# Second layer of a streaming encoder: gates on 128 partitions, prompt preparation a pair earlier, caches double-buffered and new tokens turned whole

## The chip, the cores and the metric

One NeuronCore of a Trainium2 chip runs the whole program. The metric is the device time of one execution in microseconds; several executions are made and their median is given. One further execution is recorded by the profiler, and all trace rows below come from it. Engines are written as in the profile: PE is TensorE (matmul), PEld its weight loads, DVE VectorE, ACT ScalarE, POOL GpSimd, SP SyncE, which only issues transfers here. SP and ACT each have a queue of DMAs.

## What is computed

One step of an encoder with two layers, over 1152 tokens in nine tiles of 128: a prompt of 1024 tokens, and 8 running streams with 16 new tokens each and caches of 512. Layer 1 is an mLSTM mixer and an FFN and is not touched. Layer 2 has 16 heads of width 64 and attends with a forgetting term. The part that matters:

```python
logf = log_sigmoid(f + b_f)                  # per head and token, beside K and V
cum  = cumsum(logf_all, axis=1)              # cache first, then new tokens
s    = einsum('bqhd,bkhd->bhqk', q, k) * B_HD ** -0.5
s    = s + cum_q[..., :, None] - cum_k[..., None, :]
p    = softmax(where(mask, s, -inf))         # causal
o    = einsum('bhqk,bkhd->bqhd', p, v)
```

Products are made from two halves (a value rounded to fp32r, and the rest), so that each needs two or three matmuls.

## The kernel before

The program is a sequence of scopes. Each has a stream of instructions per engine, synchronised by semaphores; each engine runs its stream in order; a barrier over all engines ends a scope. Around the change they are: `linear` for w_kvf, `linear` for w_qg, `fox_gates`, `fox_prompt`, `fox_running`, then `linear` for w_o.

`linear` computes the forget gates at its end (lines 494 to 504) as three thirds of 384 tokens on 16 partitions (one per head). ACT copies them out of PSUM (line 551) and SP stores them with one DMA as [16, 1152] (line 431).

`fox_gates` (lines 1416 to 1503) loads these rows, the bias and the eight caches of log values on SP. On 16 partitions DVE adds the bias (1469), computes the logarithm of the sigmoid with ACT (lines 808 to 825), scans the 1024 prompt tokens (1473), splits the result into two halves for `ncp_d` (1475, 1477), and scans cache and new tokens of each stream, 528 elements, eight times (1481), after PE has transposed the caches (1498) and ACT copied them. It also makes a mask and a parity vector (1487 to 1489).

`fox_prompt` (lines 1513 to 1969) works in eight pairs of heads. The scores of a pair are computed in 24 units: twelve groups (a block of 512 queries against 128 keys) times two heads. Two groups are a batch; `weigh` then multiplies four units of probabilities with v. Into this stream PE fits, in an order written out by hand in `AHEAD_OF_GROUP`, work for the next pair:

- `prep`, parts 0 to 3: four transposes of k or q, copied by ACT (`high`, 1825) and subtracted by DVE (`low`, 1890). Parts 0 and 1 are the first 512 tokens of k and q, parts 2 and 3 the rest. Before, parts 0 and 1 stand in group 0, parts 2 and 3 in group 1.
- `maximum`, twelve pieces for each of two heads: a matmul of the high halves (1724) whose row maximum DVE takes (1898). Before: four in each of groups 2 to 7.
- `turn_max`, one per head, in groups 6 and 8: the maxima become a row (1732), which ACT copies (1832) and SP puts into qx (1626).

These share three banks of PSUM. The operands kx, ky, qx, qy have two slots, pair j uses slot j % 2; kq, into which k and q are loaded, is single. Two extra rows of kx hold the two halves of the negated cumulative sum; SP loads them from DRAM (1612), and the first maximum of a pair waits for them:

```python
if n == 0:
    pe.wait_ge(high_done, PREP * (j + 1))
    pe.wait_ge(nc_loaded, 32 * (j + 1))
```

SP's order for pair j (lines 1630 to 1638) is: `load_kq(j+1)`, which waits until all four parts of pair j are transposed; `spread_halves(j)`, which waits until ACT has copied them and issues four copies of 256 KB between partitions; `place_max(j, 0)` and `place_max(j, 1)`, one row of maxima each; `load(j+1)`, two extra rows of kx and v. ACT also issues the load of the first cache of k, `run_k` (1867). POOL adds up the probabilities (1654) and zeroes rows of qx. At the end of each pair DVE splits one stream's cumulative sum (1936, 1938).

`fox_running` (lines 1975 to 2246) handles one stream after another, in a hardware loop over pairs of streams whose first and last passes are peeled. Per stream: PE transposes k of the next stream (2069) between the two halves of the scores (2092 to 2097), transposes the probabilities (2105, 2107) and the next stream's new k and q (2080), and multiplies with v (2120, 2123). k is in a single buffer, so SP waits for its last transpose before it loads the next one (2021); v has two slots. The cumulative sum enters the scores as one matmul over 48 partitions (high half, gap, low half).

Of the kernel before, what the change touches and what calls it, by code (L numbers as in the profile page):

```python
# [11 lines left out]
P = 128  # L12
# [351 lines left out]
def linear(nc, g, xth, xtl, tag, w, segments, gates=None, **source):  # L364
# [5 lines left out]
    with Scope(nc, tag) as s:  # L370
# [21 lines left out]
        if gates:  # L392
            g_col, g_n, g_dst = gates
# [3 lines left out]
            g_psum = [s.ps(f"g{i}", [P, THIRD]) for i in range(3)]  # L397

# [10 lines left out]
        with nc.Block() as block:  # L409

            @block.sync
            def _(sp):
                if normed:
                    sp.dma_start(gain_small[:, :], normed[0][1].to_broadcast((P, B_HD))).then_inc(gain_loaded, 16)
# [13 lines left out]
                if gates:  # L428
                    sp.dma_start(g_raw[:, :, :], wv[:, :, g_col:g_col + g_n]).then_inc(g_loaded, 16)
                    wait(sp, g_copied, 3)  # L430
                    sp.dma_start(g_dst, g_out[:, 0:T_ALL]).then_inc(g_stored, 16)
                    wait(sp, g_stored, 16)
# [74 lines left out]
            def _(act):  # L507
# [40 lines left out]
                if gates:  # L548
                    for j in range(3):
                        act.wait_ge(g_ready, j + 1)  # L550
                        act.activation(g_out[:, j * THIRD:(j + 1) * THIRD], g_psum[j][0:g_n, :], ACT.Copy).then_inc(g_copied, 1)
# [864 lines left out]
def fox_gates(nc, g, gates_d, b_f, cache_logf, logf_prompt, logf_sample, ncp_d):  # L1416
    with Scope(nc, "fgates") as s:
        lf, u, w, lw, ones = (s.sb(n, [B_H, T_ALL]) for n in ("lf", "u", "w", "lw", "ones"))
        bias, cached = s.sb("bias", [B_H, 1]), s.sb("cached", [P, DEC_BATCH, PAST_T, B_H])
        lall, ncd, ncp = s.sb("lall", [B_H, DEC_BATCH, DK]), g.ncd, s.sb("ncp", [B_H, SEQ])  # L1420
        ncs, ncp_split = s.sb("ncs", [B_H, 2, SEQ], fp32r), s.sem("ncp_split")
        out, wide = g.logf_out, s.sb("wide", [P, DEC_BATCH, DEC_SEQ])
        loaded, filled, made, own_made, abs_done, exp_done, sum_done, ln_done, lf_done, out_turned, out_copied, turned, copied, cum_done, stored, chain_sem, wide_made = (
            s.sem(n) for n in ("loaded", "filled", "made", "own_made", "abs", "exp", "sum", "ln", "lf_done", "out_turned", "out_copied",
                               "turned", "copied", "cum_done", "stored", "chain", "wide"))
        banks = [s.ps(f"turn{i}", [P, CB]) for i in range(2)]
        outp = s.ps("outp", [P, NT, B_H])
        with nc.Block() as block:

            @block.sync  # L1430
            def _(sp):
                sp.dma_start(lf[:, :], gates_d).then_inc(loaded, 16)
                sp.dma_start(bias[:, :], b_f.rearrange("(h o) -> h o", o=1)).then_inc(loaded, 16)
                for k in range(DEC_BATCH):
                    sp.dma_start(cached[:, k], cache_logf[k].rearrange("(t p) h -> p t h", p=P)).then_inc(loaded, 16)
                sp.wait_ge(ncp_split, 2)
                sp.dma_start(ncp_d, f32(ncs[:, :, :])).then_inc(stored, 16)
                sp.wait_ge(out_copied, 1)
                sp.dma_start(logf_prompt[0].rearrange("(t p) h -> p t h", p=P), out[:, 0:NP, :]).then_inc(g.late_stored, 16)
                sp.dma_start(logf_sample.rearrange("s t h -> (s t) h"), out[:, NP, :]).then_inc(g.late_stored, 16)  # L1440
                sp.wait_ge(stored, 16)

            @block.gpsimd
            def _(pool):
                pool.memset(ones[:, :], 1.0).then_inc(filled, 1)
                pool.memset(g.own[:, :], 1.0).then_inc(filled, 1)
                pool.memset(wide[:, :, :], 0.0).then_inc(filled, 1)
                pool.wait_ge(filled, 3)
# [9 lines left out]
            @block.scalar  # L1458
            def _(act):
                log_sigmoid_act(act, u[:, :], (w[:, :], lw[:, :]), (abs_done, 1), exp_done, (sum_done, 1), ln_done)  # L1460
                for k in range(DEC_BATCH):
                    act.wait_ge(turned, k + 1)
                    act.activation(lall[:, k, 0:PAST], banks[k % 2][0:B_H, :], ACT.Copy).then_inc(copied, 1)

            @block.vector
            def _(dve):
                c = Chain(dve, chain_sem)
                dve.wait_ge(loaded, 16 * (2 + DEC_BATCH))
                c.link(dve.tensor_scalar(lf[:, :], lf[:, :], bias[:, :], None, ALU.add))
                log_sigmoid_dve(dve, c, lf[:, :], u[:, :], w[:, :], lw[:, :], abs_done, exp_done, sum_done, ln_done)  # L1470
                dve.sem_inc(lf_done, 1)
                dve.wait_ge(filled, 3)
                dve.tensor_tensor_scan(ncp[:, :], ones[:, 0:SEQ], lf[:, 0:SEQ], 0.0, ALU.mult, ALU.subtract).then_inc(cum_done, 1)
                dve.wait_ge(cum_done, 1)
                dve.tensor_copy(ncs[:, 0, :], ncp[:, :]).then_inc(ncp_split, 1)
                dve.wait_ge(ncp_split, 1)
                dve.tensor_tensor(ncs[:, 1, :], ncp[:, :], f32(ncs[:, 0, :]), ALU.subtract).then_inc(ncp_split, 1)
                c.link(dve.tensor_copy(lall[:, :, PAST:DK], lf[:, SEQ:T_ALL].rearrange("h (s t) -> h s t", t=DEC_SEQ)))
                for k in range(DEC_BATCH):
                    dve.wait_ge(copied, k + 1)  # L1480
# [876 lines left out]
```

## Time and profile before

| | us |
|---|---|
| median of three runs | 3707.41 |
| lowest, highest | 3703.96, 3712.02 |
| the profiled execution, device time | 3702.33 |
| span of its trace, first to last instruction | 3700.9 |
| mean granted TensorE clock, share of full speed | 0.919 |

A row of a timeline has start, duration, engine, line, operation, output<-inputs, shapes and count; in brackets the idle time before it and what ended it. Consecutive equal instructions are merged. A row of the waits has who waited for what: total us, times, longest us. PEclk is the granted clock as a share of 2.4 GHz.

### The profile page before, as it was taken

The page shows a single profiled execution, that of the slowest core. Times are in us where ns is not written, and L with a number is a line of the kernel's source. Part 1 is how long each engine was busy: PE and PEld are TensorE (multiplying, and loading weights), DVE is VectorE, ACT ScalarE, POOL GpSimd, SP SyncE. Part 2 cuts the span into 40 slices and gives each one's busy share as a digit, 9 for nine tenths or more (in the row PEclk, how much of TensorE's full clock was granted, in tenths as well). Part 3 has the DMA queues.
Part 4 walks back from the last instruction along what each step waited for, and adds up shares of the span by engine and source line. Part 5 has one row for each costly group of instructions (what it writes and reads, how often), then busy time and mean ns, then how long its engine had stood idle before and what let it go on. Part 6 is the DMA issues. An engine that isn't in the chain of part 4 may idle for free. (4 is left out here: it accounts for less than half of the span.)

```text
span 3700.9 us, 44090 instructions
## 1 busy us (share of the span) xinstructions
PE 3307.5 (89%) x17420; PEld 2844.9 (77%) x17420; DVE 1265.9 (34%) x1953; ACT 630.6 (17%) x1255; POOL 1207.5 (33%) x690
## 2 busy tenths in 40 slices
PE   7996696579999999997989948887868999999999
PEld 6885574468999999986867836665556899999998
DVE  3001333733323332336216155552333422332233
ACT  3111121211000000002112114443311100000000
POOL 5330121532333234304323115563042233323430
PEclk9998556789999999998989969998878999999999
DMA  4220312411111111102212123324641111111111
GB/s 148 89 84 30 80 63 56 156 43 35 57 45 34 34 51 45 40 1 86 86 64 88 63 60 93 92 64 147 232 151 40 35 57 45 34 34 55 46 36 52
DMA packets 177300, 254.41 MB, mean 69 GB/s; under 512 B 33684, under 2 KB 114840, under 8 KB 177160
## 3 DMA queue, kind: packets, MB, share of 16 engines
q1 hardware_dynamic: 140808, 183.45, 16.0%
q10 hardware_dynamic: 34448, 64.01, 4.9%
q0 software_dynamic: 1920, 5.24, 0.5%
q8 instruction: 85, 1.39, 0.2%
q14 instruction: 39, 0.32, 0.0%
HBM read 194.23 MB, written 50.44 MB: 66 GB/s over the span
## 5 line engine op out<-in xcount | busy, mean ns | idle before, releaser
L799 DVE TENSOR_TENSOR g_x<-ffn_y,g_x 128x512 f32<-128x512 f32 x396 | 273.9, 692 | 419.4 <-PE ffn_y L726 419.4
L791 DVE TENSOR_TENSOR ffn_hid<-ffn_up,ffn_hid 128x384 f32<-128x384 f32 x132 | 73.6, 558 | 706.3 <-PE ffn_up L705 706.3
L724 PE MATMUL ffn_y<-ffn_down_h,ffn_hid_h 128*128 128x512 f32 x792 | 308.2, 389 | 4.2 <-issue 4.2
L726 PE MATMUL ffn_y<-ffn_down_h,ffn_hid_l 128*128 128x512 f32 x792 | 308.5, 390 | 0.0
L725 PE MATMUL ffn_y<-ffn_down_l,ffn_hid_h 128*128 128x512 f32 x792 | 308.5, 389 | 0.0
L61 POOL TENSOR_TENSOR ffn_down_h<-ffn_raw_a,g_one 128x2048 fp32r<-128x2048 f32 x22 | 80.2, 3647 | 646.9 <-PE ffn_y L726 646.9
L760 ACT ACTIVATE ffn_hid_h<-ffn_hid 128x384 fp32r<-128x384 f32 x132 | 69.5, 527 | 996.7 <-DVE ffn_hid L791 996.7
L61 POOL TENSOR_TENSOR ffn_gate_h<-ffn_raw_a,g_one 128x1024 fp32r<-128x1024 f32 x44 | 88.7, 2015 | 330.1 <-DMA ffn_raw_a<-in_w_gu_dram 247.5
L703 PE MATMUL ffn_gate<-A_xth,ffn_gate_h 128*128 128x384 f32 x528 | 178.1, 337 | 7.1 <-DVE A_xtl L328 7.1
L703 PE MATMUL ffn_gate<-B_xth,ffn_gate_h 128*128 128x384 f32 x528 | 177.9, 337 | 6.9 <-DVE B_xtl L328 6.9
L1654 POOL TENSOR_TENSOR fprompt_acc<-fprompt_acc,fprompt_prob 128x512 f32<-128x512 f32 (+3 forms) x160 | 151.6, 948 | 90.5 <-ACT fprompt_prob L1841 75.0
L490 PE MATMUL w_in_y<-w_in_wh,A_xth 128*128 128x512 f32 x432 | 170.4, 394 | 8.3 <-POOL w_in_wl L447 8.3
L705 PE MATMUL ffn_gate<-A_xtl,ffn_gate_h 128*128 128x384 f32 x528 | 177.1, 336 | 0.0
L705 PE MATMUL ffn_gate<-B_xtl,ffn_gate_h 128*128 128x384 f32 x528 | 177.1, 335 | 0.0
L704 PE MATMUL ffn_gate<-B_xth,ffn_gate_l 128*128 128x384 f32 x528 | 177.1, 335 | 0.0
L704 PE MATMUL ffn_gate<-A_xth,ffn_gate_l 128*128 128x384 f32 x528 | 177.1, 335 | 0.0
L705 PE MATMUL ffn_up<-B_xtl,ffn_up_h 128*128 128x384 f32 x528 | 176.5, 334 | 0.0
L705 PE MATMUL ffn_up<-A_xtl,ffn_up_h 128*128 128x384 f32 x528 | 176.5, 334 | 0.0
L703 PE MATMUL ffn_up<-A_xth,ffn_up_h 128*128 128x384 f32 x528 | 176.5, 334 | 0.0
L703 PE MATMUL ffn_up<-B_xth,ffn_up_h 128*128 128x384 f32 x528 | 176.5, 334 | 0.0
L704 PE MATMUL ffn_up<-A_xth,ffn_up_l 128*128 128x384 f32 x528 | 176.4, 334 | 0.0
L704 PE MATMUL ffn_up<-B_xth,ffn_up_l 128*128 128x384 f32 x528 | 176.4, 334 | 0.0
(462 smaller groups left out, 7762.1 us busy)
## 6 DMA issues: line engine op xcount, KB each, us to landing
ffn_raw_b<-in_w_gu_dram SPq DMA_DIRECT2D x22, 1024.0 KB
ffn_raw_a<-in_w_down_dram SPq DMA_DIRECT2D x22, 1024.0 KB
ffn_raw_a<-in_w_gu_dram SPq DMA_DIRECT2D x20, 1024.0 KB, 5.2
frun_v<-in_cache_v_dram SPq DMA_DIRECT2D x8, 2048.0 KB, 10.0
B_run_k<-in_cache_k_dram SPq DMA_DIRECT2D x7, 2048.0 KB
qkvo<-w_in_stage ACTq DMA_DIRECT2D x54, 256.0 KB, 2.0
w_in_raw<-in_w_in_a_dram SPq DMA_DIRECT2D x24, 512.0 KB, 3.6
out_dram<-w_kvf_stage ACTq DMA_DIRECT2D x36, 256.0 KB, 2.0
```

What stands on the lines that cost most here:

```text
L61: return pool.tensor_tensor(out, in_, ones, ALU.mult)
L490: pe.matmul(psum[bank][:, :], xth[:, k, xs], wh[:, par, k], start=(k == 0), stop=False)
L703: pe.matmul(banks[j][:, :], h[:, f, k], xth[:, k, thirds[j]], start=(k == 0), stop=False)
L704: pe.matmul(banks[j][:, :], l[:, f, k], xth[:, k, thirds[j]], start=False, stop=False)
L705: ins = pe.matmul(banks[j][:, :], h[:, f, k], xtl[:, k, thirds[j]], start=False, stop=(k == KC - 1))
L724: pe.matmul(yp[c][:, :], hh[:, f, ts], dh[:, f, cs], start=(f == 0), stop=False)
L725: pe.matmul(yp[c][:, :], hh[:, f, ts], dl[:, f, cs], start=False, stop=False)
L726: ins = pe.matmul(yp[c][:, :], hl[:, f, ts], dh[:, f, cs], start=False, stop=(f == FG - 1))
L760: act.activation(hh[:, f, thirds[j]], hid[:, thirds[j]], ACT.Copy).then_inc(hid_high, 1)
L791: dve.tensor_tensor(hid[:, thirds[j]], up[j][:, :], hid[:, thirds[j]], ALU.mult).then_inc(prod_done, 1)
L799: dve.tensor_tensor(xs, yp[c][:, :], xs, ALU.add).then_inc(added, 1)
L1654: pool.tensor_tensor(to, to, new, ALU.add).then_inc(summed, 1)
```

## The change

**Gates.** `linear` takes the forget gates' bias and adds it in ACT's three copies (Identity with a bias in place of Copy); the rows are stored with two DMAs, prompt and streams apart. `fox_gates` works on 128 partitions of 144 elements: partition h*8+c has chunk c of the prompt of head h (128 tokens), and partition k*16+h has the 16 new tokens of stream k. One scan gives the sum within a chunk; a product with a matrix of ones below the diagonal in each head's block gives the sum of the earlier chunks. The caches are loaded by ACT's queue, laid out so that one group of four transposes turns all eight, and one scan of 512 and one of 16 replace the eight. The halves go to `ncp_d`, now laid out (2, 16, 1024), and to `g.cum_h` and `g.cum_l`.

```diff
+                sp.dma_start(lf[:, 0:P], gates_p.rearrange("h (c n) -> (h c) n", n=P)).then_inc(loaded, 16)
                 for k in range(DEC_BATCH):
-                    sp.dma_start(cached[:, k], cache_logf[k].rearrange("(t p) h -> p t h", p=P)).then_inc(loaded, 16)
+                    sp.dma_start(lf[k * B_H:(k + 1) * B_H, P:W], gates_s[:, k * NEW:(k + 1) * NEW]).then_inc(loaded, 16)
+                for l in range(2):
+                    sp.wait_ge(split, l + 1)
+                    sp.dma_start(ncp_d[l].rearrange("h (c n) -> (h c) n", n=P), f32(halves[:, l, :])).then_inc(stored, 16)
...
+                dve.tensor_tensor_scan(cum[:, :], ones[:, 0:P], lf[:, 0:P], 0.0, ALU.mult, ALU.subtract).then_inc(scanned, 1)
+                dve.wait_ge(prefix_ready, 1)
+                c.link(dve.tensor_copy(before[:, :], before_p[:, 0:1]))
+                c.link(dve.tensor_scalar(cum[:, :], cum[:, :], before[:, :], None, ALU.add))
...
+                dve.tensor_tensor_scan(cached_cum[:, 0:PAST], one_row[:, :], cached_p[:, :], 0.0, ALU.mult, ALU.subtract).then_inc(scanned, 1)
...
+                pe.matmul(before_p[:, 0:1], earlier[:, :, :].rearrange("p h c -> p (h c)"), cum[:, P - 1:P], start=True, stop=True).then_inc(prefix_ready, 1)
```

**Prompt.** Parts 0 to 2 of `prep` move to the last three groups, for the pair after the next one; part 3 is in group 0, and the maxima, two to four a group, begin in group 0 too. Before the first pair everything of pair 0 is done in the order prep, maxima, turn_max; then come four scores and parts 0 to 2 of pair 1. SP issues `load(j)` after `spread_halves(j)`.

```diff
+    FIRST_PARTS = PREP - 1
+    MAXIMA = [(e, n) for e in range(2) for n in range(NPC)]
+    AHEAD_OF_GROUP = {0: [(1, ("prep", FIRST_PARTS))]}
+    taken = 0
+    for n, count in enumerate((2, 3, 3, 3, 3, 3, 3, 4)):
+        AHEAD_OF_GROUP.setdefault(n, []).extend((1, ("max", e, i)) for e, i in MAXIMA[taken:taken + count])
+        taken += count
+    AHEAD_OF_GROUP[6].append((1, ("turn_max", 0)))
+    AHEAD_OF_GROUP[8] = [(1, ("turn_max", 1))]
+    for n in range(FIRST_PARTS):
+        AHEAD_OF_GROUP[NG - FIRST_PARTS + n] = [(2, ("prep", n))]
...
                     if j + 1 < B_PAIRS:
                         load_kq(j + 1)
                     spread_halves(j)
+                    if j:
+                        load(j)
                     place_max(j, 0)
                     place_max(j, 1)
-                    if j + 1 < B_PAIRS:
-                        load(j + 1)
...
+                    pe.wait_ge(high_done, PREP * j + (2 if qt < QT else PREP))
                     if n == 0:
-                        pe.wait_ge(high_done, PREP * (j + 1))
                         pe.wait_ge(nc_loaded, 32 * (j + 1))
```

DVE no longer splits a stream at the end of each pair; `select_heads` is one copy of the identity into `g.cum_sel`, [128, 16, 128].

**Running streams.** k gets a second buffer, and SP loads k of stream i when stream i-2 is turned. All new k and q (128 tokens) are loaded at once, turned before the first stream in four groups of four transposes, and copied by DVE: two copies of k, sixteen of q (64 partitions, 128 elements each). The hardware loop is unrolled. The cumulative sum enters with high and low halves apart, over 128 partitions:

```diff
-                        if not below(i, 1):
-
-                            wait(sp, turned, i * B_PAIRS)
-                            sp.dma_start(k[:, :, :], kc[i]).then_inc(k_loaded, 16)
-                        if not below(i, 1):
-                            wait(sp, small_turned, 2 * i)
-                        sp.dma_start(small[:, 0], kn_d[i]).then_inc(kn_loaded, 16)
-                        sp.dma_start(small[:, 1], qn_d[i]).then_inc(qn_loaded, 16)
+                        if not below(i, SLOTS):
+
+                            wait(sp, turned, (i - 1) * B_PAIRS)
+                        if not below(i, 1):
+                            sp.dma_start(k[slot][:, :, :], kc[i]).then_inc(k_loaded[slot], 16)
...
-                    pe.matmul(ps[:, 0:PAST], g.cum_sel[:, e, :], g.cum_hl[:, i, 0:PAST], start=False, stop=True)
-                    pe.matmul(ps[:, CB:CB + NS], g.cum_sel[:, e, :], g.cum_hl[:, i, PAST:DK], start=False, stop=True).then_inc(scores_ready, 1)
+                    heads = g.cum_sel[:, 2 * i + e, :]
+                    pe.matmul(ps[:, 0:PAST], heads, g.cum_h[:, 0:PAST], start=False, stop=False)
+                    pe.matmul(ps[:, 0:PAST], heads, g.cum_l[:, 0:PAST], start=False, stop=True)
+                    pe.matmul(ps[:, CB:CB + NS], heads, g.cum_h[:, PAST:DK], start=False, stop=False)
+                    pe.matmul(ps[:, CB:CB + NS], heads, g.cum_l[:, PAST:DK], start=False, stop=True).then_inc(scores_ready, 1)
```

## Rows read from the trace of the kernel before

**Rows 1.** The head of the page

```profile
span 3700.9 us, 44090 instructions
...
PE 3307.5 (89%) x17420; PEld 2844.9 (77%) x17420; DVE 1265.9 (34%) x1953; ACT 630.6 (17%) x1255; POOL 1207.5 (33%) x690
```

**Rows 2.** Busy time by stretch: stretch, length, engines' busy us, PEclk, DMA share, GB/s

```profile
2154.70:2195.20 40.50, 7.66 (x41) 4.18 (x41) 30.14 (x24) 9.25 (x12) 1.91 (x6) 0.54 0.12 14
...
2229.00:2543.90 314.90, 276.51 (x1619) 193.51 (x1618) 162.77 (x320) 131.72 (x277) 189.44 (x213) 0.97 0.29 77
2543.90:2560.40 16.50, 9.53 (x68) 7.04 (x68) 1.44 (x4) 5.06 (x9) 0.29 (x1) 0.71 0.92 310
2560.40:2669.50 109.10, 91.60 (x1075) 65.27 (x1076) 34.72 (x108) 35.99 (x79) 9.44 (x17) 0.87 0.72 246
```

**Rows 3.** Timelines of the gate stage, DVE, and ACT's second table load

```profile
2161.72 0.81 DVE L1469 TENSOR_SCALAR fgates_lf<-fgates_lf,fgates_bias 16x1152 f32<-16x1152 f32 x1 [103.81 <-DMA fgates_cached<-in_cache_logf_dram]
...
2165.12 1.28 ACT L812 ACT_TABLE_LOAD   x1
...
2167.68 7.34 DVE L822 RECIPROCAL fgates_w<-fgates_w 16x1152 f32<-16x1152 f32 x1 [0.42 <-ACT fgates_lw L812]
...
2179.31 2.28 DVE L1473 TENSOR_TENSOR_SCAN fgates_ncp<-fgates_ones,fgates_lf 16x1024 f32<-16x1024 f32 x1
...
2193.31 0.29 DVE L1488 TENSOR_TENSOR fgates_wide<-fgates_wide,B_own 128x128 f32<-128x128 f32 x1
2193.63 0.37 DVE L1489 TENSOR_REDUCE B_mask_new<-fgates_wide 128x16 f32<-128x128 f32 x1
```

**Rows 4.** Waits of PE in the prompt attention, 2229 to 2538

```profile
PE fprompt_turn L1724 <- DVE fprompt_mx L1898: 13.0, 26, 1.3
PE fprompt_turn L1709 <- DVE fprompt_ky L1890: 9.0, 7, 1.3
...
PE fprompt_turn L1724 <- DVE fprompt_qy L1890: 2.5, 7, 0.4
```

**Rows 5.** Timeline of SP, one pair of the prompt attention

```profile
2316.22 0.40 SPq L1604 DMA_DIRECT2D fprompt_kq<-out_dram  x1
...
2318.00 0.60 SPq L1621 DMA_DIRECT2D fprompt_ky<-fprompt_kx  x1
...
2321.80 0.60 SPq L1622 DMA_DIRECT2D fprompt_qy<-fprompt_qx  x1
...
2344.06 0.73 SPq L1612 DMA_DIRECT2D fprompt_kx<-neg_cum_prompt  x2
```

**Rows 6.** Busy time by stretch, same pair; the last two columns are DMA share, GB/s

```profile
2317.00:2318.00 1.00, 1.00 (x7) 0.38 (x4) 0.99 (x2) 0.96 (x2) 0.00 (x0) 1.00 0.38 109
...
2326.00:2327.00 1.00, 1.00 (x11) 1.00 (x11) 0.21 (x1) 0.13 (x1) 1.00 (x2) 1.00 0.08 29
```

**Rows 7.** Timelines of SP and PE, rows of maxima of the first pair

```profile
2222.06 4.97 SPq L1626 DMA_DIRECT2D fprompt_qx<-fprompt_mrow  x2
...
2228.47 0.77 PE L1746 MATMUL fprompt_scores<-fprompt_qx,fprompt_kx 128*128 128x512 f32 x1 [1.38 <-DMA fprompt_qx<-fprompt_mrow]
```

**Rows 8.** The loads of vn in the running streams, from issue

```profile
DMA to landing us min/median/max: 8.4/9.7/13.2
```

**Rows 9.** Waits of PE in the running streams, 2560 to 2700

```profile
PE frun_turn L2069 <- DMA B_run_k<-in_cache_k_dram: 17.5, 7, 5.7
```

**Rows 10.** Busy time by stretch, behind the longest of these waits; PEclk is third last

```profile
2562.00:2564.00 2.00, 2.00 (x10) 1.43 (x9) 0.00 (x0) 1.74 (x5) 0.00 (x0) 0.50 1.01 403
```

**Rows 11.** Timeline of PE in one running stream

```profile
2582.40 0.50 PE L2096 MATMUL frun_scores<-B_cum_hl,B_cum_sel 48*128 48x512 f32 x1
2582.74 0.17 PE L2097 MATMUL frun_scores<-B_cum_hl,B_cum_sel 48*128 48x16 f32 x1
...
2586.82 0.63 PE L2105 MATMUL frun_pturn<-g_ident,frun_prob 128*128 128x128 f32 x4 [0.35 <-DVE frun_ptn L2221]
...
2589.81 1.08 PE L2120 MATMUL frun_o_psum<-frun_v,frun_pt 128*32 128x128 f32 x32 [0.28 <-DVE frun_o L2232]
```

**Rows 12.** Timeline of DVE, queries of the first stream

```profile
2551.82 0.61 DVE L2201 COPY frun_qb<-frun_small_p 64x128 f32<-64x128 f32 x2 [13.91 <-PE frun_small_p L2080]
```

More of the change, by code:

```diff
@@ L412, in _ @@
             def _(sp):
+                if gates and g_bias is not None:
+                    sp.dma_start(g_add[:, :], g_bias.rearrange("(h o) -> h o", o=1)).then_inc(g_add_loaded, 16)
                 if normed:
@@ L1408, in _, with fox_gates @@
                         dve.tensor_tensor(cv, bank, cv, ALU.add).then_inc(c_done, 1)
-def fox_gates(nc, g, gates_d, b_f, cache_logf, logf_prompt, logf_sample, ncp_d):
+def fox_gates(nc, g, gates_p, gates_s, cache_logf, logf_prompt, logf_sample, ncp_d):
+    NEW = DEC_SEQ
+    W = P + NEW
     with Scope(nc, "fgates") as s:
[L1418 to L1427, printed above, removed]
+        lf, u, w, lw, ones = (s.sb(n, [P, W]) for n in ("lf", "u", "w", "lw", "ones"))
+        one_row = s.sb("one_row", [P, PAST])
+        cached = s.sb("cached", [P, PAST_T, DEC_BATCH, B_H])
+        cum, before, cached_cum = s.sb("cum", [P, P]), s.sb("before", [P, 1]), s.sb("cached_cum", [P, DK])
+        earlier = s.sb("earlier", [P, B_H, DEC_BATCH])
+        halves = s.sb("halves", [P, 2, P], fp32r)
+        wide = s.sb("wide", [P, DEC_BATCH, DEC_SEQ])
+        (loaded, cached_loaded, filled, made, own_made, abs_done, exp_done, sum_done, ln_done, lf_done, out_turned, out_copied, turned, scanned,
+         prefix_ready, split, stored, chain_sem) = (
+            s.sem(n) for n in ("loaded", "cached_loaded", "filled", "made", "own_made", "abs", "exp", "sum", "ln", "lf_done", "out_turned", "out_copied",
+                               "turned", "scanned", "prefix_ready", "split", "stored", "chain"))
+        cached_p, out_p, new_p, before_p = s.ps("cached_p", [P, CB]), s.ps("out_p", [P, P]), s.ps("new_p", [P, P]), s.ps("before_p", [P, CB])
         with nc.Block() as block:
@@ L1474, in _ @@
[L1474 to L1480, printed above, removed]
-                    dve.tensor_tensor_scan(ncd[:, k, :], ones[:, 0:DK], lall[:, k, :], 0.0, ALU.mult, ALU.subtract).then_inc(cum_done, 1)
@@ L1953, in _ @@
                 dve.wait_ge(made, 4)
-                for n in range(NG):
-                    fill(0, n)
+                fill(BEFORE)
+                fill(START)
                 for j in range(B_PAIRS):
@@ L2029, in load @@
                         sp.dma_start(vn[:, slot], vn_d[i]).then_inc(vn_loaded[slot], 16)
+                sp.dma_start(small[:, 0], kn_all).then_inc(kn_loaded, 16)
+                sp.dma_start(small[:, 1], qn_all).then_inc(qn_loaded, 16)
                 wait(sp, g.late_stored, 16 * 2)
-                run(sp, DEC_BATCH // SLOTS, load)
+                for i2 in range(DEC_BATCH // SLOTS):
+                    load(i2)
             @block.gpsimd
             def _(pool):
-                pool.memset(qb[:, :, :], 0.0).then_inc(filled, 1)
+                pool.memset(qb[:, :, :, :], 0.0).then_inc(filled, 1)
                 def store(i):
```

258 lines of the change are left out of this document (125 added, 133 removed).

## Prediction

> **What bounds the kernel now.** I first read the head of the page [rows 1]: TensorE is busy for 89% of the span, but the projections and the two FFNs, which the change leaves alone, hold most of that. So the busy time by stretch came next [rows 2]. The change touches three stretches. The gate stage, 40.5 us, keeps TensorE busy for 7.7 us and VectorE for 30.1: it is one VectorE chain. The prompt attention, 314.9 us from its first scores, has TensorE busy for 276.5 at a granted clock of 0.97: TensorE sets it, with 38 us of gaps. The running streams, 109.1 us for six of the eight, have TensorE busy for 91.6 at clock 0.87 and the DMA engines at 0.72.
>
> **Gate stage.** The timeline of VectorE [rows 3] starts at 2161.7, 7 us after the stage, when ten loads have landed. Nearly everything then goes by elements per partition: the reciprocal takes 7.34 us for 1152, the prompt scan, which starts at 2179.3, 2.28 for 1024 (2.2 ns each), and eight cache scans of 528 follow. The chain runs to 2194.0. After the change, 144 elements lie on each of 128 partitions. The start stays: nine gate loads on SP instead of ten, the eight cache loads beside them on ACT, which is free until the exponential. Then, scaled by elements with a 128-wide operation at 0.29 [rows 3]: five elementwise operations 1.5, exponential and logarithm about 0.3 each, the second table load 1.28 (it stays, [rows 3]), reciprocal 0.92+0.1, and 0.2 at each of four hand-overs. That is 4.9 us, where the old chain took 17.6 (2161.7 to 2179.3). Prompt scan 0.4; the product that adds up earlier chunks, its copy and its addition 1.2; the two halves 0.4; two output copies 0.5; one scan of 512 and one of 16, 1.3; splitting 528 elements 1.1; mask and parity as now 0.8. Together 5.7, so VectorE ends near 2172.3 instead of 2194.0: **-21.7**. Two stores of the prefix instead of one lie beside this; at 2.1 us each from issue [rows 7] they land by 2171.5. In the projection before, the bias load is hidden (it is due 200 us later), the bias is added in copies that exist, and one more store is issued before the end: **+0.4**. If Identity forced a table load, 1.3 more [rows 3]. No row shows Identity; I count nothing and keep 1.3 for the range. The Trainium skill (ScalarE: Activation LUTs, Table sets) says cheap functions, identity among them, are in every set; by that the count of nothing holds. Sum **-21.3**, between -24 and -17.
>
> **Prompt attention.** TensorE's waits there [rows 4] are 13.0 us on the maxima's reductions, 9.0 and 2.5 on preparation. Two or three maxima a group, and three preparations in three different groups, take most of the 24.5 away. ACT's two copies a part now stand between exponentials in the last groups, so I take **-20**, between 0 and -24.5. The selector copy (once, about 2 us) replaces a memset, four casts and eight splits on VectorE, which is busy for 163 of 315 us [rows 2]: hidden.
>
> The order of SP is what costs. Follow one pair: [rows 5] show SP at 2316.22, just after the last transpose of the preparation, issuing the loads of the next k and q (1 MB together), at 2318.00 to 2322.40 four copies of halves (1 MB, waiting for ACT's copies), and only at 2344.06 the two rows of the negated cumulative sum (kx from neg_cum_prompt). Before, that was early enough: those rows are for the next pair, whose first maximum comes two groups into it. After the change load(j) stands behind load_kq(j+1) and spread_halves(j), both of which wait for the last preparation part of pair j; and that part is now in group 0, with maximum(j, 0, 0), which waits for nc_loaded, right behind it on TensorE. So TensorE stands from the end of the transposes until SP has issued two loads and four copies and the small rows have landed behind 2 MB of its own queue. By [rows 5] the rows would be issued at 2322.4 and 2322.8; by [rows 6] the DMA engines work from 2317 until shortly after 2326. With about 1 us for completion: 2326.9, that is 10.8 us after 2316.1. That small transfers share the fate of the large one issued ahead of them is seen at the vn loads, 64 KB each right behind 2 MB of v: they land 9.7 us after issue in the median [rows 8]. Ends: a small transfer in an empty queue took 2.1 us (issued at 2226.35, the second of [rows 7], used at 2228.47); with four copies at 0.6 each and no backlog the stall would be 1.9 + 2.4 + 0.4 + 2.1 = 6.8; with 2.1 after the queue has emptied 12.3. I take 10.8, as the queue is seen full. No other TensorE work can be slipped in, as everything else is behind the waiting matmul.
>
> There are seven such stalls. In the first, the 2 MB load of run_k shares the engines (it would take 6.8 us at the 310 GB/s of [rows 2]): I add 3. In the last there is no k and q load: 8. Sum 13.8 + 5 x 10.8 + 8 = **+75.8**, between 48 and 90. The granted clock: after the wait of 5.7 us that ended at 2560.4 it was still 0.50 in 2562 to 2564 (1.2 instead of 2.4 GHz) [rows 10], 4 us at half pace, 2 lost. Seven times, with a little less in the first: **+13**, between 0 and 20. The opening order puts both turn_max behind all maxima, so the first scores wait for their row: **+0.8**, up to 3. Prompt: **+69.6**.
>
> The Trainium skill (DMA: Bandwidth & Descriptors, Why a DMA increments its semaphore by 16 and not by 1) says that a transfer over two partitions runs on two engines. By that rule it would wait for those two rings alone, and if these empty early the stall is what issue allows. As a mechanism of this kernel: second row issued at 2322.8, plus 2.1, is 8.8 after 2316.1, so 7 x 2.0 = 14 us less in all. The mean share of sixteen engines in [rows 6] can't exclude it; it is rival B.
>
> **Running streams.** TensorE waits for a cache load seven times, 17.5 us, 5.7 of it before the first [rows 9]; a second buffer removes the six others, -11.8: 2 MB are then issued a whole stream ahead. With these waits go the stretches at clock 0.5 behind them, -6. Added: per half a second product with the cumulative sum and a second small one. [rows 11] show 0.34 from one to the next, so 16 x 0.34 = +5.4. The transposes of the new k and q between the p transposes (0.67) were cover for VectorE: TensorE waited 0.35 and 0.28 behind them [rows 11], and without them waits for the same VectorE operations. That gives nothing. Turning k at once after scores puts ACT's exponential between its copies: 0.3 x 7 = +2. At the start, four rounds of transposes and copies replace two. The queries cost 16 copies of 64 partitions at 0.3 [rows 12], 4.8, plus the new k, twice 0.7 as an estimate for 512 elements, and the transposes: first scores at 2560 instead of 2552.6, k of stream 1 turned from 2562.7 instead of 2560.4: +2.3, as the wait for the load is then over. Unrolling: counted as nothing, no row prices the loop. Sum **-8.1**, between -36 (the streams at the DMA's pace of 10.4 us for 4.2 MB) and +3.
>
> **The sum** is -21.3 + 69.6 - 8.1 = +40.2 on the 3702.3 us of the profiled execution (span 3700.9, 1.4 around it), 3742.5. The median of the runs, 3707.4, lies 5.1 above that execution, so against it **3747**. Of one measurement of this kernel 0.2%, 7.4 us, can be told from no change.
>
> **Rivals.** A (other side): the maximum does not stall, because the wait for nc_loaded is met when TensorE gets there. Place: the first maximum of group 0. Price: without stalls and their clock the sum is -48.6, so 3659; the point from which it decides is 7 us of stall and clock per pair (48.6/7). For it: no wait of this kind is in the trace now. Against it: even an empty queue gives 6.8, plus clock. Chance 0.08. B: the rows land as soon as issue allows, 8.8 instead of 10.8: 3733, 0.20. C: the running streams reach the DMA's pace, 28 less: 3719; for it the DMA share 0.72, against it TensorE's 91.6 busy of 109.1; 0.07. D: ACT or the full queue delays the copies further, 12.3 a pair and none of the smoothing: 3778; 0.10. My forecast 0.55. That the change doesn't do what it says is not open: the order is written out.
>
> **Numbers.** The range takes B, C and part of D, with the bounds of the gate stage: 3708 to 3778. It is wide because the stall is multiplied by seven. Faster by over 0.2% (under 3700): A and a corner of B with C, 0.10. Within 0.2%: C with B, 0.08. Slower 0.82.
>
> **What would show it.** In the changed trace: PE fprompt_turn (the first maximum) waiting for a DMA of kx from neg_cum_prompt seven times, 8 to 13 us each; clock 0.5 after each; the waits on reductions mostly gone. Gate stage near 19 us. No wait for cache k after the first stream, intervals of some 15.5 us. If the first is missing, the forecast is wrong by its main term.

## The result and the profile after

The changed kernel takes **3730.01 us** in the median of four runs (3727.16 to 3736.64). The kernel before, run beside it, takes 3708.51 (3703.96 to 3712.02). The ratio is 1.0061, with a 95% interval from 1.0043 to 1.0079: slower by 0.6%. Forecast were 3747 and slower, with a range from 3708 to 3778. The profiled execution took 3727.16, its span 3725.7.

Where the 24.8 us between the two spans come from, by stage (each stage from its first instruction to that of the next):

| stage | before | after | difference | forecast |
|---|---|---|---|---|
| projection ahead, to the gate stage | 2154.7 | 2155.6 | +0.9 | +0.4 |
| gate stage | 40.5 | 17.8 | -22.7 | -21.7 |
| prompt attention | 348.7 | 414.5 | +65.8 | +69.6 |
| running streams, to the first transpose of w_o | 174.7 | 153.3 | -21.4 | -8.1 |
| the rest, untouched | | | +2.2 | 0 |

Three stages moved, two of them by some 22 us down, and the prompt attention gave back more than both. The first row says nothing: with the same changed projection the gate stage starts anywhere from 2123.4 to 2160.2 in the traces below. Busy time by stretch of the changed kernel (stretch, length, engines' busy time, then PEclk, DMA share, GB/s), which answers to [rows 2]:

```profile
2155.60:2173.40 17.80, 2.23 (x8) 1.34 (x8) 7.94 (x21) 3.21 (x4) 2.49 (x11) 0.50 0.24 32
2206.30:2588.00 381.70, 286.47 (x1620) 203.80 (x1621) 150.32 (x299) 131.06 (x278) 190.56 (x213) 0.84 0.24 63
2604.50:2700.00 95.50, 81.33 (x1049) 58.37 (x1042) 32.12 (x98) 35.72 (x78) 9.43 (x17) 0.98 0.79 286
```

TensorE's granted clock fell from 0.97 to 0.84 in the prompt attention and rose from 0.87 to 0.98 in the streams. VectorE's 30.1 us in the gate stage became 7.9. Its timeline there, which answers to [rows 3]:

```profile
2161.61 0.31 DVE L827 SCALAR_TENSOR_TENSOR fgates_u<-fgates_lf 128x144 f32<-128x144 f32 x1 [102.81 <-DMA fgates_lf<-fox_gates_running]
...
2164.02 1.05 DVE L833 RECIPROCAL fgates_w<-fgates_w 128x144 f32<-128x144 f32 x1 [1.13 <-ACT fgates_lw L823]
...
2166.24 0.42 DVE L1494 TENSOR_TENSOR_SCAN fgates_cum<-fgates_ones,fgates_lf 128x128 f32<-128x128 f32 x1
...
2168.73 1.20 DVE L1506 TENSOR_TENSOR_SCAN fgates_cached_cum<-fgates_one_row,fgates_cached_p 128x512 f32<-128x512 f32 x1
...
2171.99 0.37 DVE L1516 TENSOR_REDUCE B_mask_new<-fgates_wide 128x16 f32<-128x128 f32 x1
```

The chain starts where it did and ends at 2172.4, forecast 2172.3. In the prompt attention, TensorE's waits (total, times, longest), which answer to [rows 4]:

```profile
PE fprompt_turn L1759 <- issue: 64.6, 6, 12.0
PE fprompt_turn L1759 <- DMA fprompt_kx<-neg_cum_prompt: 14.5, 1, 14.5
...
PE fprompt_turn L1759 <- DVE fprompt_o L1952: 2.9, 7, 0.4
PE fprompt_turn L1759 <- DVE fprompt_mx L1931: 2.5, 7, 0.4
```

That is seven waits of the first maximum, 79.1 us; only the first is put down to the DMA by name. "issue" means that the profile found no releaser, but the timelines of SP and PE over one of the six show what the engine was waiting for:

```profile
2312.92 0.60 PE L1744 MATMUL fprompt_turn<-g_ident,fprompt_kq 128*128 128x128 f32 x4
...
2313.55 0.39 SPq L1639 DMA_DIRECT2D fprompt_kq<-out_dram  x1
2313.99 0.58 SPq L1640 DMA_DIRECT2D fprompt_kq<-fox_q  x1
2314.78 0.98 SPq L1656 DMA_DIRECT2D fprompt_ky<-fprompt_kx  x1
...
2317.50 1.35 SPq L1657 DMA_DIRECT2D fprompt_qy<-fprompt_qx  x1
2318.90 1.63 SPq L1647 DMA_DIRECT2D fprompt_kx<-neg_cum_prompt  x2
...
2324.47 0.45 PE L1759 MATMUL fprompt_turn<-fprompt_kx,fprompt_qx 128*128 128x128 f32 x1 [10.95 <-issue]
```

SP needs 7.0 us from the last transpose (2313.5) to the end of the second row's issue (2320.5); the row frees TensorE 3.9 us later. By the same timeline the five stalls in the middle last 10.8 to 12.0 us and the last one 8.5. In [rows 5] the same issue stood at 2344, long after the copies, where nobody waited for it.

### The profile page after: what moved, and what is told of

The parts are those of the page before. It is cut to its first block and busy times, and to the rows that moved or that the text cites. A ratio compares the mean times of both kernels' runs of the same rounds, so it can differ in the third digit from the quotient of the medians.

```text
span 3725.7 us, 43698 instructions
## 1 busy us (share of the span) xinstructions
PE 3296.1 (88%) x17307; PEld 2842.5 (76%) x17307; DVE 1227.5 (33%) x1931; ACT 619.9 (17%) x1239; POOL 1210.6 (32%) x694
```

## Experiments

Stage times are of the profiled execution of each kernel. Totals of different sittings are not compared with each other: the kernel before itself had medians of 3709.4, 3710.0 and 3685.6 in the three sittings, since the untouched stages vary, while its prompt stage did not (348.8 in a later kernel with that stage untouched).

**1. The two rows ahead of everything else on SP.**

```
+                load_sums(0)
                 load(0)
                 for j in range(B_PAIRS):
+                    if j:
+                        load_sums(j)
                     if j + 1 < B_PAIRS:
                         load_kq(j + 1)
                     spread_halves(j)
                     if j:
                         load(j)
```

(load_sums(j) is the wait and the two transfers into kx, taken out of load(j).)

> Prompt attention only: SP issues the two rows of the negated cumulative sum of pair j before the k and q of pair j+1; all else as in the changed kernel. My theory (the maximum waits only because these rows stand behind two loads and four copies on SP and behind 2 MB of its queue): the seven stalls of the first maximum, 79 us together in the changed kernel, go to under 1 us each, and the granted clock over the prompt stage rises from 0.84 to about 0.97. Time 3730 - 79 - 12 = 3639 us, below both kernels. Rival 1 (the clock was not lost to the stalls but to what ran ahead of the stage): stalls gone, clock still 0.84 to 0.88, time about 3651. Rival 2 (something else is late right behind: the halves' copies or the exponential): a new wait of 3 to 7 us per pair at the second maximum or the first scores, time 3665 to 3700.

Measured: 3651.1 us (3640.98 to 3666.17), ratio to the kernel before 0.985 (0.978 to 0.993): faster than both. The prompt attention takes 343.4 us, 71.1 less than in the changed kernel. The waits there, and the stage by stretch:

```profile
PE fprompt_turn L1765 <- DVE fprompt_qy L1929: 6.3, 7, 1.2
PE fprompt_turn L1765 <- DVE fprompt_o L1958: 5.5, 12, 1.2
PE fprompt_turn L1765 <- DVE fprompt_mx L1937: 2.5, 7, 0.4
```

```profile
2209.80:2514.20 304.40, 285.39 (x1619) 201.41 (x1619) 148.85 (x298) 131.24 (x279) 189.79 (x211) 0.92 0.30 78
```

The seven stalls are gone, so they were the order of SP's issues. But the stage lies only 5 us under the one of before: the clock stands at 0.92, not at 0.97. The time is that of rival 1 of the expectation, but neither account is whole. The clock lies between its 0.84 to 0.88 and the theory's 0.97, and new short waits (the first two rows above) stand where the stalls were. Between the opening and the last sums the clock falls to 1.2 GHz eight times. Four times that is in or close behind a wait of 1.2 us for VectorE, four times there is hardly any wait ahead (0.4 us or less in the last 4 us). One place of each kind, by stretch, then the second on TensorE's timeline:

```profile
2297.00:2299.00 2.00, 0.79 (x9) 0.68 (x7) 1.50 (x3) 0.98 (x3) 0.91 (x2) 1.00 0.72 217
2299.00:2301.00 2.00, 2.00 (x7) 1.47 (x9) 1.66 (x4) 0.00 (x0) 0.00 (x0) 0.51 1.20 306
...
2331.00:2333.00 2.00, 2.00 (x21) 2.00 (x20) 1.41 (x3) 1.90 (x5) 1.71 (x3) 1.00 0.00 0
2333.00:2335.00 2.00, 2.00 (x13) 2.00 (x12) 1.09 (x3) 0.00 (x0) 1.15 (x2) 0.54 0.00 0
```

```profile
2331.37 1.89 PE L1813 MATMUL fprompt_turn<-g_one,fprompt_acc 128*128 128x1 f32 x16
2333.12 1.07 PE L1819 MATMUL fprompt_o_turn<-g_ident,fprompt_os 128*128 128x128 f32 x4
```

Here TensorE is busy throughout; right ahead of the fall it did sixteen one-column products, and the transposes of the output were beginning. In the kernel before the clock falls three times in this part of the stage, each time behind these sums too.

**2. The prompt attention in the order of before, gates and streams changed.** AHEAD_OF_GROUP, the calls of fill and the place of load(j + 1) are those of before:

```
-    AHEAD_OF_GROUP = {0: [(1, ("prep", FIRST_PARTS))]}
-    (maxima 2, 3, 3, 3, 3, 3, 3, 4 a group, parts 0 to 2 in the last three groups)
+    AHEAD_OF_GROUP = {0: [("prep", 0), ("prep", 1)], 1: [("prep", 2), ("prep", 3)]}
+    for i in range(6):
+        AHEAD_OF_GROUP[2 + i] = [("max", i // 3, 4 * (i % 3) + n) for n in range(4)]
```

> Gate stage and running streams of the changed kernel, the prompt attention in its order of before. My theory (the three stretches add up independently): 3708.5 - 22.7 (gates) - 21.4 (streams) + 2 (rest) = 3666 us, with the first scores of the prompt stage to its end at about 345 to 349 us and the six intervals of the running streams' k turns at 14.8 us each. Rival (the streams were quick in the changed kernel because the prompt stage ahead of them ran at a low clock and left room; their true gain is the 8.1 that I had forecast): clock near 0.87 to 0.92 in the streams, intervals of 16 to 17 us, time about 3679.

Measured: 3661.87 us (3649.39 to 3670.6), ratio 0.988 (0.980 to 0.996). Prompt attention 347.8, streams 156.8 with 14.8 us from one stream to the next, at clock 0.98. The stages add up as the theory said (3666), and the streams keep their gain without a slow prompt stage ahead of them: its rival is out. The stretch and the waits beside those of the first experiment:

```profile
2206.60:2515.40 308.80, 276.28 (x1616) 193.66 (x1616) 146.90 (x297) 132.62 (x279) 188.38 (x211) 0.97 0.28 77
```

```profile
PE fprompt_turn L1750 <- DVE fprompt_mx L1924: 13.0, 26, 1.3
PE fprompt_turn L1735 <- DVE fprompt_ky L1916: 9.0, 7, 1.3
```

TensorE is idle for 32.5 us here and for 19.0 in experiment 1, so the spread order saves 13.5 of waiting. But it is busy for 276.3 here and 285.4 there, with the same matmuls: 9.1 more, at clock 0.92 instead of 0.97. Of the saving 4.4 us are left. How firm that is, kernels with the same prompt order show: the spread order with timely rows took 343.4, 342.3 and 340.9 us (here and in experiments 7 and 8; busy 285.4, 283.2 and 281.6), the order of before 348.7, 347.8 and 348.8 (busy 276.8, 276.3 and 277.0). In the mean the spread order is worth 6.2 us, with 6.7 more busy time.

**3 and 4. Where the rows stand in the queues.** In one kernel SP issues the two rows behind the k and q loads (1 MB) and ahead of the four copies; in the other ACT issues them on its own queue behind its last copy of the part:

```
                     if j + 1 < B_PAIRS:
                         load_kq(j + 1)
+                    if j:
+                        load_sums(j)
                     spread_halves(j)
```

> As the changed kernel, but SP issues the two rows after the k and q loads of the next pair and before the four copies of halves. My theory (a small transfer lands only when what its own queue holds ahead of it has landed): rows issued 1 to 2 us after the last transpose, behind 1 MB, so a stall of 5 to 6.5 us instead of 10.8 to 11.3 per pair; 7 x 5 = 35 us less, and little of the clock back: about 3695 us, 3685 to 3700. Rival (the issue path alone decides, rows land 2.1 us after issue): stall 3.3 to 3.9, about 3680.

```
+                            if j and item[1] == PREP - 1:
+                                sums_by_act(j)
```

> As the changed kernel, but the two rows are issued on ACT's own queue, right behind ACT's last copy of the preparation, while SP issues its 2 MB. If the backlog of the queue itself is what holds small rows back: ACT's queue is empty, they land 2.1 to 2.5 us after issue, stall 3.5 to 4.5 us per pair, time 3730 - 7 x 7 = about 3681 less a little clock. If instead the DMA engines are shared by all queues and the 2 MB in flight delay any transfer: stall 7 to 9 us, time 3705 to 3715. ACT spends about 1.2 us per pair on the two issues in either case.

Measured: with the rows between, 3699.36 us, ratio 0.998 (0.994 to 1.002), prompt attention 380.0; by ACT 3671.03 us, ratio 0.991 (0.987 to 0.994), prompt attention 358.5. The waits of the first and of the second of the two kernels:

```profile
PE fprompt_turn L1765 <- issue: 31.7, 5, 6.8
PE fprompt_turn L1765 <- DMA fprompt_kx<-neg_cum_prompt: 9.4, 1, 9.4
```

```profile
PE fprompt_turn L1763 <- issue: 16.6, 5, 3.4
PE fprompt_turn L1763 <- DMA fprompt_kx<-neg_cum_prompt: 6.0, 1, 6.0
```

6.3 us a pair in the one, 3.3 in the other. One pair of each, SP and PE of the first, ACT and PE of the second:

```profile
2288.84 1.08 SPq L1647 DMA_DIRECT2D fprompt_kx<-neg_cum_prompt  x2
...
2294.52 0.45 PE L1765 MATMUL fprompt_turn<-fprompt_kx,fprompt_qx 128*128 128x128 f32 x1 [6.77 <-issue]
```

```profile
2298.77 0.56 ACTq L1860 DMA_DIRECT2D fprompt_kx<-neg_cum_prompt  x2
...
2302.09 0.44 PE L1763 MATMUL fprompt_turn<-fprompt_kx,fprompt_qx 128*128 128x128 f32 x1 [3.37 <-issue]
```

From the end of the issue the rows take 4.6 us behind 1 MB of their own queue, and 2.8 on an empty one while SP's k, q and copies are under way. So both parts of the forecast stall are seen apart: the issues ahead of the rows, and the queue's own backlog, 1.8 us of it for 1 MB. The expectation for a free issue path alone, 3.3 to 3.9 in the first kernel, is out, and so is that of 7 to 9 in the second; its 3.3 lies just under the 3.5 to 4.5 of the theory, and its time 10 us under the 3681. The Trainium skill (DMA: Bandwidth & Descriptors, Queues, rings and completion order) has it that SP's and ACT's queues have rings of their own, which each DMA engine serves in turn; the two traces agree, 2.8 against 4.6.

**5 and 6. The last preparation part moved.** Behind the first two maxima of the first group, and then into the second group between its second and third maximum; all else as in experiment 1:

```
-    AHEAD_OF_GROUP = {0: [(1, ("prep", FIRST_PARTS))]}
+    AHEAD_OF_GROUP = {}
...
+    AHEAD_OF_GROUP[0].append((1, ("prep", FIRST_PARTS)))
```

(in the second, AHEAD_OF_GROUP[1].insert(2, ...) in place of the last line).

> As the run with the rows of the sums first, but in the first group the last preparation part stands behind the two maxima instead of ahead of them. In that run TensorE waited seven times for VectorE's qy (6.3 us) and some of 5.5 us for o at these maxima, and a stretch at 1.2 GHz followed in most pairs. Theory (the third maximum waits for the PSUM bank that the part just ahead of it holds, and the low clock there follows the waits): qy waits under 2 us, four of eleven stretches at half clock in the prompt stage gone, stage 343.4 -> about 332 to 336 us, time about 3642. Rival (the low clock comes from the chain of small products itself, one-column sums and transposes, not from the waits): waits gone but clock as before at 0.92, stage about 338. Rival 2: the part moved later makes the k and q loads or the copies late: new wait at the first scores, stage 345 or more.

> As the previous one, with the last preparation part in the second group, between its second and third maximum. Theory: the transposes move away from the one-column sums and o transposes of the pair's start, so that the small products no longer stand in one block; half-clock stretches fewer than in the run with the part behind the first two maxima, stage 330 to 336. Rival: the fifth maximum, the first that needs the second half of k, waits for ACT's copies of this part, 1 to 2 us a pair: stage 345 or more.

Measured: 3662.06 us (3631.74 to 3673.12), ratio 0.987 (0.981 to 0.992), prompt attention 351.4; and 3652.17 us (3608.35 to 3677.15), ratio 0.980 (0.972 to 0.987), prompt attention 345.3. Both miss the 330 to 336. The stretches of the two:

```profile
2188.60:2501.00 312.40, 292.91 (x1621) 205.31 (x1620) 147.48 (x298) 130.86 (x279) 189.41 (x211) 0.89 0.30 76
```

```profile
2192.10:2498.40 306.30, 286.12 (x1621) 201.91 (x1620) 148.72 (x298) 131.58 (x279) 189.73 (x211) 0.91 0.30 77
```

TensorE's idle time is 19.5 and 20.2, as in experiment 1 with 19.0: one wait only took the place of another. In the first kernel the wait for qy is still 4.6 us, and 3.9 for o came at the moved part. The second is what its rival said, 1.3 us a pair for ACT's copies and a stage of 345:

```profile
PE fprompt_turn L1766 <- ACT fprompt_qx L1866: 9.0, 7, 1.3
```

The busy time is 292.9 and 286.1 for the same matmuls, with the clock. The first kernel's 351.4 lies outside the 340.9 to 343.4 of the same work in the other order, through the clock and not through waiting; the second's 345.3 only just. Each is one trace, and the changed kernel's own two traces differ by 4.2 us (experiment 10). Which stretch of the order does it was not found. In the traces of experiments 1, 5 and 6 most of the falls to 1.2 GHz come right behind the sixteen one-column sums and the output's transposes, or behind a preparation part and the waits of 0.3 to 1.3 us after it.

**7. One k buffer in the running streams.** As experiment 1, with

```
-        k, small = (g.run_k, s.sb("k", [P, PAST_T, D])), s.sb("small", [P, 2, D])
+        k, small = (g.run_k, g.run_k), s.sb("small", [P, 2, D])
...
+                            wait(sp, turned, i * B_PAIRS)
```

> As the run with the rows of the sums first, but all eight running streams share one k buffer, so that the 2 MB of a stream's k are issued only once the k before it is turned. Prompt stage unchanged at 343 us. Theory (the streams' gain of 21 us in the changed kernel is the second k buffer, its waits and the clock behind them): waits for cache k come back six times, 2 to 3 us each, granted clock in the streams falls from 0.98 to 0.86 to 0.90, streams 155.2 -> 172 to 177 us, time about 3670. Rival (the gain is the new order inside a stream, with k turned at once behind the scores): no or short waits, streams at 156 to 162.

Measured: 3654.35 us (3645.64 to 3658.07), ratio 0.985 (0.983 to 0.988); streams 156.1, at clock 0.98, against 155.2 with two buffers. My theory fell. Only two streams wait for k, 2.0 us in all, though its load is issued where the kernel before issued it. TensorE has 7.8 us of other work between the last transpose of one stream's k and the first of the next (2629.1 to 2636.9 in the changed kernel), and 7.7 in the kernel of experiment 9: with one buffer k has to be issued and to land in that time. What is different is how soon it does; the DMA issues of the running streams, from issue to landing, of this kernel:

```profile
B_run_k<-in_cache_k_dram SPq DMA_DIRECT2D x6, 2048.0 KB, 8.0
frun_v<-in_cache_v_dram SPq DMA_DIRECT2D x6, 2048.0 KB, 8.4
```

In the kernel before, v took 10.0 us in the median, and k freed TensorE 8.6 to 10.6 us after issue, in four of the seven streams over 9.8; one of them, on the timelines of SP and PE:

```profile
frun_v<-in_cache_v_dram SPq DMA_DIRECT2D x6, 2048.0 KB, 10.0
```

```profile
2604.77 0.39 SPq L2021 DMA_DIRECT2D B_run_k<-in_cache_k_dram  x1
...
2614.99 3.47 PE L2069 MATMUL frun_turn<-g_ident,B_run_k 128*128 128x128 f32 x16 [2.65 <-DMA B_run_k<-in_cache_k_dram]
```

This kernel lacks one thing on that queue: the 64 KB of new k and 64 KB of new q per stream, which the changed kernel loads once.

**8. The small loads put back.** As experiment 7, and each stream loads its new k and q as before, into a tile that nobody reads:

```
+                            sp.dma_start(spare[:, 0], kn_d[i]).then_inc(unused, 16)
+                            sp.dma_start(spare[:, 1], qn_d[i]).then_inc(unused, 16)
```

> As the run with one k buffer, plus the two loads of 64 KB on 16 partitions per stream that the kernel before had (new k and q), here into a tile that nobody reads. One buffer alone had cost nothing (streams 156.1 us, two short waits), while the kernel before waited seven times with the same buffer. Theory (these small loads on SP's queue, between k and v, make the 2 MB of k land 9 to 10.5 us after issue instead of 8): waits for cache k come back in most of the six intervals, 1 to 2.5 us, granted clock under 0.93, streams 163 to 172 us. Rival (the small loads cost nothing, the new order inside a stream gives k's transfer its time): streams 156 to 158, k lands in 8 to 8.5 us.

Measured: 3648.1 us (3633.22 to 3672.11), ratio 0.991 (0.986 to 0.996) in a sitting where the kernel before had 3685.6; streams 168.1, 12.0 more than in experiment 7. All six waits are back, and k lands in 9.1 us:

```profile
PE frun_turn L2103 <- DMA B_run_k<-in_cache_k_dram: 8.6, 6, 2.0
```

```profile
B_run_k<-in_cache_k_dram SPq DMA_DIRECT2D x6, 2048.0 KB, 9.1
frun_v<-in_cache_v_dram SPq DMA_DIRECT2D x6, 2048.0 KB, 9.5
```

128 KB beside 4 MB, 3% of the bytes, delay each 2 MB by 1.1 us, and at one buffer that is just what is lacking. The theory stands for the landing and the waits. Not for the clock: it is 0.96 where under 0.93 was expected. Of the 12.0 us 8.3 lie in the seven intervals from stream to stream; the other 3.7 lie in the last stream and behind it, where nothing waits for k and the clock fell 31 us ahead of the stage's end instead of 19. No run shows that the loads did that.

**9. The kernel before with a second k buffer, and nothing else.**

```
-        k, small = g.run_k, s.sb("small", [NS, 2, D])
+        k, small = (g.run_k, s.sb("k", [P, PAST_T, D])), s.sb("small", [NS, 2, D])
```

with k[slot], a semaphore per buffer, and SP's wait one stream earlier.

> The kernel before with one edit: a second k buffer in the running streams, so that a stream's k is issued a stream ahead. Gate and prompt stages as before (40.5 and 348.7 us). Theory (in the kernel before the buffer is what is missing, even if in the changed kernel other edits cover for it): no waits for cache k after the first, granted clock in the streams from 0.87 to about 0.98, streams 174.7 -> 154 to 160 us, so about 17 us less: 3693. Rival (the loop over pairs of streams and the small transposes hold the rest): streams 162 to 168, about 3700.

Measured: 3675.45 us (3640.26 to 3689.34), ratio 0.995 (0.990 to 1.000); streams **152.6** instead of 174.7, prompt attention 348.8. Busy time by stretch and the waits for k:

```profile
2543.70:2641.70 98.00, 90.20 (x1169) 64.56 (x1168) 37.34 (x115) 40.56 (x91) 9.43 (x17) 0.98 0.80 292
```

```profile
PE frun_turn L2070 <- DMA frun_k<-in_cache_k_dram: 5.8, 1, 5.8
```

Of seven waits only the first is left, and the clock is 0.98. In the traced stage the buffer alone gives 22.1 us, with the loop, the small transposes and the single cumulative product of before. The total moved by less, 10.2 us, and its interval reaches 1.000, so the gain rests on the stage and its waits. All other edits of the change to the streams together give nothing: the changed streams took 153.3 us in the first trace and 153.4 to 158.8 in seven others. From one stream's scores to the next they need 14.79 us, and this kernel 14.50; TensorE's timelines of the changed kernel and of this one:

```profile
2634.92 1.06 PE L2111 MATMUL frun_scores<-frun_kt,frun_qb 128*32 128x512 f32 x8
...
2649.71 1.07 PE L2111 MATMUL frun_scores<-frun_kt,frun_qb 128*32 128x512 f32 x8
```

```profile
2586.45 1.06 PE L2093 MATMUL frun_scores<-frun_kt,frun_qb 128*32 128x512 f32 x8
...
2600.95 1.06 PE L2093 MATMUL frun_scores<-frun_kt,frun_qb 128*32 128x512 f32 x8
```

**10. The changed kernel once more**, in the sitting of experiments 5 to 7:

> The changed kernel once more, beside the others on one chip, as the mark for their differences. Expected as measured at first: 3730 us, prompt stage 414.5, streams 153.3, gate stage 17.8; with the rows of the sums first 71 us of the prompt stage go, so it should lie 75 +- 8 us above that run's 3651, whose total also depends on how the two FFNs run on that chip.

Measured: 3728.77 us (3709.86 to 3744.71), ratio 1.0056 (1.0031 to 1.0082); prompt attention 418.7, streams 156.4. That is the first result again, and 74 to 77 us above the medians of experiments 7 and 6 beside it. The two stages lie 4.2 and 3.1 us above the first trace of the same kernel.

## Why the prediction was right, and where not

The sum was 3747, the median 3730.0: the sign and the main term held. Two sizes were off, the running streams (by 13.3 us) and the smoothing (by 6.5), and some terms came out right for reasons that were partly wrong.

**Gate stage.** Right in most steps: -22.7 with a forecast of -21.7, reciprocal 1.05 with 1.02 forecast, scans of the caches 1.45 with 1.3. That the chain's end was met within 0.1 us is luck. The terms of its first part add up to 5.2 us and not to the 4.9 written, and it took 4.6; the second part took 6.1 instead of 5.7. The two table loads of 1.28 are there and Identity brought none. The 0.4 for the projection can't be judged, as its end varies by more than ten us.

**The stall.** Right in place, number and size: seven, 79.1 us with 75.8 forecast, the first the longest (14.5, forecast 13.8), five of 10.8 to 12.0 (forecast 10.8), the last 8.5 (forecast 8). Inside it two errors cancel. Counted to the start of the second row's issue, as in the forecast, the issue path was put at 6.7 us and took 6.0; the landing from there was put at 4.1 and took 5.0. Its 1 us for completion comes from no row, and no run shows it apart. Experiments 3 and 4 show the two parts apart, experiment 1 takes both away. Rival A (no stall) did not occur, nor C: the streams took 14.8 us each, not 10.4; nor D, as the stalls were not 12.3 and the waits on reductions did shrink. Rival B had the rows land 2.1 us after the start of their issue, for a stall of 8.8: ACT's empty queue needs 3.0, counted alike (experiment 4), and the stall was 10.8 and more. By the rule of the Trainium skill named with B (DMA: Bandwidth & Descriptors, Why a DMA increments its semaphore by 16 and not by 1) they would wait for their own two rings alone. The rows still took 5.0 us behind the backlog; if the rule holds, these rings were not empty early, but no run shows single engines.

**Smoothing, -20.** The prompt stage between its first scores and its last sums, in the kernel before and in the changed one:

```profile
2227.20:2536.90 309.70, 276.83 (x1619) 193.99 (x1619) 162.08 (x319) 132.79 (x279) 189.08 (x211) 0.97 0.29 76
```

```profile
2205.40:2580.90 375.50, 286.61 (x1619) 203.65 (x1619) 149.42 (x297) 131.22 (x279) 189.48 (x211) 0.84 0.24 63
```

Idle time is 32.9 us before, and 88.9 after, of which 79.1 are the stalls: 9.8 without them, so -23. But 9 of these us were hidden by the stalls: once they are gone, 19.0 us of idle time stand in the stage (experiment 1), and the order itself saves some 13.5. This term failed by 6.5 us: it took the waits on reductions for gone, and others of 6.3 us for qy and 5.5 for o came in their place (experiment 1).

**Clock, +13.** The size was about right and the cause half wrong. I charged all of it to the stalls, 4 us at half pace or 2 us lost behind each. The low clock behind them lasted longer, 5.1 to 8.2 us (in the stall shown above TensorE is free at 2324.5 and the clock back at 2332.7). TensorE's busy time rose by 9.8 us in the changed kernel, and by 14.8 in its second run (291.6), 12.3 in the mean. Without the stalls it is still 6.7 above that of the old order in the mean of three kernels: this is the cost of the new order, which no term of the sum had, and 5.6 are left for the stalls' clock, by means of two and three traces that differ by up to 5 us. That 13 and 12.3 agree is therefore luck in part. So the new order, rows in time, is worth 6 us, not the 20 that the waits on reductions and preparations promised.

**Running streams, -8.1.** This is the term that failed, with -21.4, on both of its sides. The buffer was put at -17.8, waits and clock together, and gives -22.1 (experiment 9). What was too small is the clock: [rows 2] have 0.87 over 109.1 us, so 28 us at half pace and up to 14 lost, of which I took 6 back. The costs were put at 9.7 (5.4 for the extra products with the cumulative sum, 2 for ACT, 2.3 at the start), and experiment 9, which has none of them, is faster than the changed kernel by 0.7 us in the traces shown. In the full streams they come to 0.29 us a stream, 2.3 over eight, where 5.4 and 2 had been added; no run takes the three apart. The mechanism, a second buffer that ends the waits and brings the clock back, is shown by experiment 9. Not foreseen was that in the changed kernel the buffer is not even needed (experiment 7), as the small loads that delayed k had gone too. Removing the small transposes gave next to nothing, as said: TensorE waits 0.95 and 0.89 for the same VectorE operations instead.

**The rest** grew by 2.2 us without an edit; no run tells why, and it is within what the untouched stages vary by (the changed kernel's second trace has 2.9 more again).

## What to carry to other kernels

A step that is moved earlier on one engine takes its inputs with it: whoever needs a transfer sooner must also issue it sooner, and a small row behind large loads costs their issue and their bytes. Moving two 8 KB transfers by a few lines took 71 us off the prompt attention here, more than the gates and the streams together.

When a waiting time is to be smoothed away, read the granted clock beside the idle time: the same matmuls in another order, without a long wait, were busy for 276 to 293 us. And when two edits remove one wait (a buffer, and traffic beside it), each alone may give nearly the whole gain; test them apart before crediting either.

## What the runs showed of the hardware

- TensorE's clock fell to 1.2 GHz without any long wait: with idle time of 19.0 to 20.3 us in the prompt stage the clock was 0.89 to 0.94 (0.92, 0.93 and 0.94 in three traces of one order, 0.91 and 0.89 in two others), and 0.97 with 32.5 to 32.9 idle. The order with more waiting had the higher clock. In experiment 1 half of the falls came with waits of 1.2 us, the others with hardly any wait, behind one-column products and transposes.
- A small transfer freed its reader 2.8 us after the end of its issue on an otherwise empty queue while another queue had over 1 MB under way, and 4.6 us behind 1 MB of its own queue.
- Two transfers of 64 KB on 16 partitions per stream made each 2 MB load land 1.1 us later (9.1 instead of 8.0), and the seven intervals between the streams 8.3 us longer in all.
